# Compress networks with the blocks as the stationary side, in split halves, and one product for both groups' compressed scores

### What is the reference?

```python
def compress(x, pe, w1, w2):
    B, S, G, dh = x.shape
    nc = (S - CMP_LEN) // CMP_STRIDE + 1
    idx = np.arange(nc)[:, None] * CMP_STRIDE + np.arange(CMP_LEN)[None, :]
    blk = x[:, idx] + pe[None, None, :, None, :]
    blk = blk.transpose(0, 1, 3, 2, 4).reshape(B, nc, G, CMP_LEN * dh)
    return jax.nn.silu(blk @ w1) @ w2
...
        sc = jnp.einsum('bqghd,bcgd->bqghc', qb, kc).astype(jnp.float32) * scale
```

### What was edited?

The blocks, padded from 30 to 32 columns, are split into a high and a low half that lie side by side (64 columns) and become the stationary side. The compress weights pass through the ring as split units like all others, four row blocks of 256 columns to a unit, right behind chunk kvb (keys) and chunk dk (values). Per row block one matmul takes the 64 columns against the high weights and one the 32 high columns against the low weights. The result lies in rows 0 to 31 and 32 to 63; it is copied out, and four products with a stacked identity add the two parts and turn them. The compressed keys lie on a diagonal of two blocks, so one product serves both groups' heads: four per query tile instead of eight. `split` takes the rows per slab and per unit as arguments. Declarations of semaphores and buffers are left out here.

```diff
                         empty(t)
                     yield
+
+    def rows(self, name, kv):
+
+        units = self.plan.chunks[name]["units"]
+        self.low_through(units[0]["index"] + SPLIT_UNITS - 1)
+        self.turns["aux"] += 1
+        self.tenant(6 + self.turns["aux"] % 2, "hidden_rows", kv)
+        for u in units:
+            self.low_through(u["index"])
+            assert self.lows > u["index"]
+            self.add("mm_rows", u["index"], 1)
+            self.low_through(u["index"] + SPLIT_UNITS)
+            self.tick()
+        self.add("hidden_rows", kv)
...
     projections = {"kva": (O_KC, 3 * KV), "dq": (O_DQ, DIFF_W), "kvb": (O_VS, 3 * KV + N_GATES),
                    "dk": (O_DK, DIFF_W), "nq": (O_NQ, NSA_W), "dv": (O_DV, DIFF_W)}
+    cmp_after = {"kvb": "k", "dk": "v"}
     for i, (name, (c0, n)) in enumerate(projections.items()):
         plan.split(name, w_in, c0, n, i % 2, "u")
-        if name in ("dk", "nq"):
-            kv = "k" if name == "dk" else "v"
-            w1 = io[f"cmp_{kv}_w1"][0].rearrange("(j p) n -> p j n", p=P)
-            plan.raw(f"cmp_{kv}", [w1[:, 0:CMP_J // 2, :], w1[:, CMP_J // 2:CMP_J, :]])
+        if name in cmp_after:
+            plan.split(f"cmp_{cmp_after[name]}", io[f"cmp_{cmp_after[name]}_w1"][0], 0, HID, None, "blocks",
+                       per_slab=CMP_J // 2, per_unit=4)
     for i in range(4):
...
                 tt.put_off(5, tt.in_bank, "tr", "sources_T")
                 tt.put_off(8, tt.add, "compress_blocks")
+                tt.put_off(16, tt.add, "split_blocks")
             if name == "kvb" and t == 1:
...
     for name in projections:
-        if name in ("dk", "nq"):
-            kv = ("dk", "nq").index(name)
-            tt.put_off(4, lambda kv=kv: (tt.in_bank("aux", "hidden", kv),
-                                         [tt.release(i) for i in plan.chunks["cmp_" + "kv"[kv]]["slabs"]]))
         if name == "dv":
             tt.put_off(4, tt.in_bank, "aux", "compressed")
         tt.run(name, empty_projection(name))
+        if name in cmp_after:
+            kv = "kv".index(cmp_after[name])
+            tt.rows(f"cmp_{cmp_after[name]}", kv)
+            tt.put_off(2, tt.in_bank, "aux", "hidden", kv)
...
         sinT = mb("sin", [P, NT, 2, HALF])
         x2T = mg[:, 0, D:2 * D].rearrange("p (g v t) -> p g v t", g=G, v=2)
-        blk = mg[:, 1, D:D + 2 * CMP_J * G * NC].rearrange("p (v j c) -> p v j c", v=2, j=CMP_J)
+        blk = mg[:, 1, D:D + 2 * CMP_J * 32].rearrange("p (v j c) -> p v j c", v=2, j=CMP_J)
+        hidden_rows = mb("cmp_hidden_rows", [64, 2, HID])
+        both_parts = mb("sum_of_both_parts", [64, G * NC])
         hv4 = mb("cmp_hidden_spread", [P, G, KH, HPG, CPAD])
         vbd = mb("cmp_v_blocks", [P, G, HPG, DH])
         cmp_f = mb("cmp_small", [P, 2, 2 * KH * G * NC])
-        kcd = mb("cmp_kT", [P, NC])
+        kcd = mb("cmp_kT", [P, G, 16])
         pc = mb("cmp_probs", [P, NT, NSA_H, CPAD])
...
                     ada_i, part = map(int, ada_of[old])
                     sync.wait_ge(*ada_added[ada_i, 4 * part + 3])
-                elif old >= 0 and old in cmp_of:
-                    sync.wait_ge(*hidden_summed[cmp_of[old]])
                 elif old >= 0:
...
                     transposes([pj[:, t, c:c + KV] for c in (O_KS, O_KW) for t in range(NT)], in_bank(*step), step)
+                elif kind == "mm_rows":
+                    u, _ = key
+                    unit = plan.units[u]
+                    kv = "kv".index(unit["chunk"][-1])
+                    if unit["opens"]:
+                        for old in vacant("hidden_rows", kv):
+                            tensor.wait_ge(*old)
+                        tensor.wait_ge(*blocks_low[kv])
+                    tensor.wait_ge(*highs[u])
+                    tensor.wait_ge(*lows[u])
+                    _, w_high, w_low = unit_parts(u)
+                    bank = in_bank("hidden_rows", kv).ap
+                    for j in range(unit["kn"]):
+                        both = blk_split[kv][:, unit["k0"] + j, :, :]
+                        start, stop = unit["opens"] and j == 0, unit["closes"] and j == unit["kn"] - 1
+                        tensor.matmul(bank[0:64, 0:HID], both, w_high[:, j, :], start=start, stop=False, skip_group_check=True)
+                        last = tensor.matmul(bank[0:32, 0:HID], both[:, 0, :], w_low[:, j, :], start=False, stop=stop,
+                                             skip_group_check=True)
+                    last.then_inc(products.up((u, 1)), 1)
+
                 elif kind == "hidden":
                     for old in vacant(*step):
                         tensor.wait_ge(*old)
-                    tensor.wait_ge(*blocks_ready[kv])
-                    slabs = plan.chunks["cmp_" + "kv"[kv]]["slabs"]
-                    for i in slabs:
-                        tensor.wait_ge(*slab_landed(i))
+                    tensor.wait_ge(*emptied("hidden_rows", kv))
                     hid = in_bank(*step).ap[:, 0:hid_n].rearrange("p (m c) -> p m c", m=KH)
                     for m_ in range(KH):
-                        for j in range(CMP_J):
-                            w1 = slab_view(slabs[j // (CMP_J // 2)])[:, j % (CMP_J // 2), m_ * P:(m_ + 1) * P]
-                            last = tensor.matmul(hid[:, m_, :], w1, blk[:, kv, j, :], start=j == 0, stop=j == CMP_J - 1)
+                        last = tensor.matmul(hid[:, m_, :], hidden_rows[:, kv, m_ * P:(m_ + 1) * P], both_parts[:, :],
+                                             start=True, stop=True)
                     last.then_inc(hidden_summed.up(kv), 1)
...
                             tensor.wait_ge(*emptied("heads_T", "nq", t))
                     bank = in_bank(*step).ap
-                    for h in range(NSA_H):
-                        lanes = slice((h // HPG) * DH, (h // HPG + 1) * DH)
-                        if h == HPG:
-                            tensor.wait_ge(*cmp_scored[q, 0])
-                        last = tensor.matmul(bank[:, h * 16:h * 16 + NC], nqT[lanes, h % HPG, rows(q)], kcd[lanes, :],
-                                             start=True, stop=True)
-                        if h % HPG == HPG - 1:
-                            last.then_inc(cmp_scored.up((q, h // HPG)), 1)
+                    for j in range(HPG):
+                        last = tensor.matmul(bank[:, j * 32:(j + 1) * 32], nqT[:, j, rows(q)], kcd[:, :, :], start=True,
+                                             stop=True)
+                    last.then_inc(cmp_scored.up(q), 1)
...
                         in_bank(*step).semaphore, 1)
+                elif kind == "split_blocks":
+                    for kv in range(2):
+                        scalar.wait_ge(*blocks_ready[kv])
+                        copy(blk_split[kv][:, :, 0, :], blk[:, kv, :, :]).then_inc(blocks_high.up(kv), 1)
+
+                elif kind == "hidden_rows":
+                    kv, = key
+                    scalar.wait_ge(*chunk_done("cmp_" + "kv"[kv], 1))
+                    copy(hidden_rows[:, kv, :], in_bank(*step).ap[0:64, 0:HID]).then_inc(in_bank(*step).semaphore, 1)
+
                 elif kind == "hidden":
...
                 elif kind == "compressed":
                     scalar.wait_ge(*compressed_summed[0])
-                    copy(kcd[:, :], in_bank(*step).ap[:, 0:NC]).then_inc(kcd_ready.up(0), 1)
+                    scalar.wait_ge(*cmp_zeroed[0])
+                    for g in range(G):
+                        lanes = slice(g * DH, (g + 1) * DH)
+                        last = copy(kcd[lanes, g, 0:NC], in_bank(*step).ap[lanes, 0:NC])
+                    last.then_inc(kcd_ready.up(0), 1)
...
                         last = v.tensor_copy(x2T[DH:P, g, :, 0:T - 1], src[g * DH:(g + 1) * DH, :, 1:T])
                     last.then_inc(in_bank(*step).semaphore, 1)
+
+                elif kind == "split_blocks":
+                    for kv in range(2):
+                        v.wait_ge(*blocks_high[kv])
+                        v.tensor_tensor(blk_split[kv][:, :, 1, :], blk[:, kv, :, :], blk_split[kv][:, :, 0, :].bitcast(F32),
+                                        ALU.subtract).then_inc(blocks_low.up(kv), 1)
...
                     q, = key
                     bank = in_bank(*step)
-                    sc = bank.ap[:, 0:NSA_H * 16].rearrange("p (h c) -> p h c", h=NSA_H)[:, :, 0:NC]
+                    sc = bank.ap[:, 0:NSA_H * 16].rearrange("p (j g c) -> p g j c", j=HPG, g=G)
                     p_, s8 = pc[:, q, :, 0:NC], small[:, 16 + 16 * q:24 + 16 * q]
-                    v.wait_ge(*cmp_scored[q, G - 1])
+                    v.wait_ge(*cmp_scored[q])
                     if q == 0:
                         v.wait_ge(*cmp_zeroed[0])
                         v.wait_ge(*angles_landed.full)
-                    v.tensor_tensor(p_, sc, each_head(cmp_add[:, q, :]), ALU.add).then_inc(bank.semaphore, 1)
+                    for g in range(G):
```

(30 more changed lines are left out.)

### What did one profiled run look like?

One profiled execution on the slowest core, in us unless ns is written; L12 is line 12 of the kernel. 1 busy time (PEld: TensorE's weight loads), 2 busy tenths in 40 slices (PEclk: granted clock), 3 DMA queues, 4 the chain that ended last, 5 costly groups with the idle time before them and its releaser, 6 DMA issues.

```text
span 785.4 us, 9549 instructions
## 1 busy us (share of the span) xinstructions
PE 736.2 (94%) x3559; PEld 601.1 (77%) x3559; DVE 503.7 (64%) x745; ACT 374.9 (48%) x607; POOL 89.8 (11%) x118
## 2 busy tenths in 40 slices
PE   4899999999999999999999978899798999999996
PEld 3798988777777778888887757697576888888885
DVE  5754356655568778787576776857678766444534
ACT  4642255555673645445345444543453546534431
POOL 2441000110040200000000030001102122100000
PEclk9998799999999999999999999999999999999998
DMA  9866452313344688676777576563433984554411
GB/s 326 271 214 204 132 201 56 107 54 107 108 146 176 215 318 300 242 265 226 231 268 258 210 205 225 177 241 113 157 107 106 346 296 141 183 206 163 168 53 53
DMA packets 78717, 148.73 MB, mean 189 GB/s; under 512 B 3284, under 2 KB 13824, under 8 KB 78544
## 3 DMA queue, kind: packets, MB, share of 16 engines
q1 hardware_dynamic: 76464, 142.85, 52.4%
q0 software_dynamic: 1776, 4.58, 2.2%
q10 hardware_dynamic: 432, 0.70, 0.3%
HBM read 147.07 MB, written 1.05 MB: 189 GB/s over the span
## 4 chain that ended last, share of the span: by engine, by line
PE 73%; DVE 12%; ACT 5%; issue 4%; DMA 3%; POOL 2%; SPq 0%; DVEq 0%; ACTq 0%; POOLq 0%
PE bank L975 20%; PE bank L977 20%; PE bank L976 20%; DVE weights_low L1632 5%; PE bank L948 3%; PE bank L1048 2%; ACT weights_high L1277 2%; PE bank L1090 2%; DMA raw_weights<-in_w_in 1%; DMA raw_weights<-in_w_gate 1%; PE bank L1131 1%; PE bank L1168 1%; DVE ada_acc L1853 1%; DVE uT_low L1637 1%; PE bank L1092 1%
## 5 line engine op out<-in xcount | busy, mean ns | idle before, releaser
L1632 DVE TENSOR_TENSOR weights_low<-raw_weights,weights_high 128x1024 fp32r<-128x1024 f32 (+4 forms) x222 | 259.9, 1183 | 165.4 <-ACT weights_high L1277 161.1
L1277 ACT ACTIVATE weights_high<-raw_weights 128x1024 fp32r<-128x1024 f32 (+4 forms) x222 | 224.3, 1020 | 155.9 <-PE bank L977 149.0
L975 PE MATMUL bank<-weights_high,uT_high 128*128 128x512 f32 (+4 forms) x672 | 269.1, 400 | 13.6 <-DVE uT_low L1637 6.3
L977 PE MATMUL bank<-weights_low,uT_high 128*128 128x512 f32 (+4 forms) x672 | 257.4, 383 | 0.0
L976 PE MATMUL bank<-weights_high,uT_low 128*128 128x512 f32 (+4 forms) x672 | 257.0, 382 | 0.0
L975 PEld LDWEIGHTS bank<-weights_high,uT_high 128*128 128x128 f32 x672 | 128.3, 191 | 40.3 <-issue 14.1
L977 PEld LDWEIGHTS bank<-weights_low,uT_high 128*128 128x128 f32 x672 | 128.3, 191 | 24.2
L976 PEld LDWEIGHTS bank<-weights_high,uT_low 128*128 128x128 f32 x672 | 128.4, 191 | 22.1 <-issue 2.2
L975 PE MATMUL bank<-weights_high,hidden_high 128*128 128x512 f32 x216 | 86.5, 400 | 0.5 <-DVE weights_low L1632 0.5
L977 PE MATMUL bank<-weights_low,hidden_high 128*128 128x512 f32 x216 | 85.7, 397 | 0.0
L976 PE MATMUL bank<-weights_high,hidden_low 128*128 128x512 f32 x216 | 84.9, 393 | 0.0
(11 more groups left out here) (252 smaller groups left out, 612.1 us busy)
## 6 DMA issues: line engine op xcount, KB each, us to landing
raw_weights<-in_w_ff SPq DMA_DIRECT2D x32, 1024.0 KB, 5.5
raw_weights<-in_w_in SPq DMA_DIRECT2D x24, 1024.0 KB, 6.1
raw_weights<-in_w_ada SPq DMA_DIRECT2D x24, 1024.0 KB, 7.4
raw_weights<-in_w_gate SPq DMA_DIRECT2D x10, 1024.0 KB, 5.5
raw_weights<-in_w_up SPq DMA_DIRECT2D x10, 1024.0 KB, 5.4
raw_weights<-in_w_down SPq DMA_DIRECT2D x10, 1024.0 KB, 5.8
raw_weights<-in_w_out SPq DMA_DIRECT2D x8, 1024.0 KB, 5.1
raw_weights<-in_w_in SPq DMA_DIRECT2D x4, 528.0 KB, 6.2
```

The lines of the kernel that those rows point to most:

```text
L975: tensor.matmul(dst, xh, wh, start=start, stop=False)
L977: last = tensor.matmul(dst, xh, wl, start=False, stop=stop)
L1277: return scalar.activation(dst, src, ACT.Copy, **scaled)
L1632: v.tensor_tensor(w_low, src, w_high.bitcast(F32), ALU.subtract).then_inc(lows.up(u), 1)
```

### How fast was the old version?

| What | Value |
|---|---|
| Time, median of 3 runs | 788.94 us (786.42 to 792.47) |
| Profiled execution: its time, its span | 786.77 us, 785.4 us |
| Busy share of the span | PE 94%, VectorE 64%, ScalarE 48%, GpSimd 11% |
| 35 to 55 us | PE 19.79 of 20.00 us, VectorE 14.69, ScalarE 12.43, GpSimd 10.35, granted clock 1.00, DMA share 0.54 |
| 55 to 66 us | PE 11.00 of 11.00 us, VectorE 0.98, granted clock 0.77 |
| 82 to 92 us | PE 10.00 of 10.00 us, VectorE 2.63, granted clock 0.52 |
| GpSimd clears `cmp_probs` (512 elements per lane) | 0.47 us, at 39.81 us |
| TensorE idle before the transposes at 46.50 us | 0.21 us, until GpSimd's rotation of dq |

### What happened to the run time?

The edit saved 1.0% of the run time.

| | before | changed |
|---|---|---|
| Time, median | 786.42 us (785.06 to 792.47) | 778.48 us (775.71 to 785.84) |
| Profiled execution: its time, its span | 786.77 us, 785.4 us | 784.0 us, 782.7 us |

The ratio is 0.9897, with a 95% interval of 0.9873 to 0.9920: about 1% faster, or 7.9 us by the medians.

What follows compares the result with a forecast made beforehand. TensorE was taken to bound the kernel between about 35 and 125 us. Of 26.2 us removed, 16.8 stayed net of added products; waits gave back about 6, leaving 10.7: 778.2 us predicted, range 772.5 to 785.

Steps and rivals of the forecast that it cites:

- The work taken from TensorE: Compress networks: 8.89 and 10.48 us of old products go; 64 matmuls of 256 columns at 0.12 us, 7.7 us, plus 0.6 us summing.
- the low clock behind the old products: After each compress network, 512-column matmuls cost 0.43 us instead of 0.23 for about 2.7 us; some 1.35 us lost each time.
- The wait for the split blocks: Before the first compress product, TensorE idles some 2.9 us for one high, one low and a block subtraction queued behind kvb.
- VectorE's pace in the chunks behind: A compress unit occupies TensorE 0.96 us, VectorE's split 1.18 us; chunks behind start late, perhaps 2 us in all.
- GpSimd's clearings ahead of dq's rotation: Before dq's second rotation, GpSimd clears 1,024 more elements per lane while TensorE already waits: about 1.2 us.
- the way to the other side: Narrow stationary sides run products at low clock, 14 us; with VectorE behind, 787 us; no separate chance, within 1% got 0.21.
- the term of the compressed scores: Two query tiles' compressed scores: 4.1 us of old rows removed, eight score products of about 1.1 us added.

### Why the forecast time held, and why its sum did not

Main cause of the outcome: the compress products shrink on TensorE, which bounds that stretch, from 19.4 us to 7.5 us, and nearly half of what this could save is lost again to waits for split operands, and to a lower clock behind the longest of them. With the same work in another order, two units of a projection and then two compress units, each compress chunk inside the next projection and not ahead of it, the trace shows TensorE waiting for VectorE nowhere between 40 and 100 us: the stretch from dq's first product to the first attention scores takes 68.14 us instead of 74.33 in the changed kernel and 81.04 before, and the kernel 772.4 us instead of about 778.5. The ring of split weights is four units deep, and a compress chunk uses each unit only once; that this depth is what makes the splits late is argued, since no run changed it.

Point by point:

- The work taken from TensorE was sized right. Forecast: 0.12 us for a product of 256 columns, and an end to the low clock behind the old products, in all 13.8 us less for the compress networks. Measured: products 0.12 us apart, a granted clock of 1.00, and 12.9 us less over the stretch in alternating order, where TensorE runs through. Swapping the sides alone, with f32 products of raw weights and nothing split, takes 7.09 us per network and saves 6.0 us of the stretch.
- The wait for the split blocks was forecast at 2.9 us and took 3.15. That it could be bought off by an earlier place in the queue seemed plausible and fell: with the blocks split four steps earlier TensorE waits 1.04 and 2.41 us for halves of weights instead, and the time stays (778.9 us). Without the low halves of the compress weights the 2.4 us before dk remain, so VectorE's load is only a part of it. In that trace the buffer for dk's first unit was free by 52.7 us, and ScalarE came to it at 55.93 us, after other compress units and the emptying of kvb: what stands ahead in the queues is the rest.
- Two terms were too large: 2 us for VectorE's pace in the chunks behind (0.9 measured in the trace, 0.71 and 0.16), and 1.2 us for GpSimd's clearings ahead of dq's rotation (TensorE's wait grew from 0.21 to 0.62 us, in other traces with the same clearings to as much as 1.1).
- A term was missing: shortly after 3.15 us of idle the compress products run at the lower of TensorE's two clocks (1.2 instead of 2.4 GHz; granted clock 0.53 from 56 to 59 us), 0.21 us apart, for about fifteen products, 1.4 us. The forecast had the low clock only as the way to the other side, for the whole of the products. Idle and clock make 5.4 us of the 6.2 that the alternating order wins back; the other 0.8 us are not assigned.
- The step that failed most is the term of the compressed scores: 4.1 us away, 1.1 us added, a gain of 3.0 us. An f32 product of 32 columns is recorded as two passes through TensorE (eight for a tile's four products), so a tile takes 0.97 us and not 0.55; and of the 2.4 us that the two tiles save, 1.1 turn into a longer wait for the copied-out probabilities (1.62 us instead of 0.48 with the old scores). At similar granted clocks the new scores are worth 1.0 to 1.2 us.

So the gain is 6.7 us from the compress stretch (7.7 forecast) and 1.0 to 1.2 from the scores (3.0 forecast), close to the 7.9 us between the medians, against 10.7 us forecast. The time still came out at 778.5 us where 778.2 was forecast, and that was luck: the kernel before was taken at 788.94 us, the median of three executions, and over eleven its median is 786.42, which cancels most of the difference. A right time is no proof of a right sum.

### What carries over to other kernels?

Count what a chunk needs per refill of a ring and not only per kernel: a compress chunk keeps TensorE busy for 3.8 us, and the splitting of the next four units takes VectorE 4.8 us (four at 1.2). Alternating with chunks that use each unit twice, with each compress chunk inside the next projection, hid the same splitting (778.5 us to 772.4). When an earlier place in a queue removes one wait, look at the next instruction that waits before counting the gain. And before splitting an operand into halves, time the plain swap of sides: here f32 with raw weights was as fast (779.2 us) as halves in a bad order.

### What did the runs show of the hardware?

GpSimd and VectorE shut each other out, and which of them loses can differ between executions of the same program. In the execution of 784.0 us a subtraction of 816 elements per lane, which otherwise takes 1.0 us, took 4.29: it began with GpSimd's eight additions and ended 0.9 us after them. In the next trace of the same kernel the subtraction took 1.05 us, and GpSimd's additions 4.10 us instead of 3.27. The alternating kernel showed the slow pattern once too, with 4.30 us, in an execution of 778.5 us against a median of 772.9. The Trainium skill, "SBUF — State Buffer", section "SBUF: two separate sides", says that the two share a port pair as an exclusive lock that the first to start holds for the whole instruction, when VectorE reads two operands from SBUF and GpSimd reads there too. The trace agrees that one side is shut out, but VectorE's wait went over a whole row of eight instructions, not one.

The slow pattern went with the clock some microseconds earlier. In the executions profiled here in which the granted clock was 0.68 or 0.79 between 28 and 36 us, the four kvb subtractions took 5.3 to 8.1 us in all; in those at 1.00 there they took 3.9 to 4.4 us. A slower start of dq may shift the two engines against each other; that the clock is what decides was not tested by itself.

With GpSimd's clearings moved to the start, a VectorE operation with a single tile as operand took 3.19 us instead of 0.25: it ended at 28.69 us, when GpSimd's five clearings (26.21 to 28.64 us) were done. GpSimd's issue of a DMA stood just ahead of them, from 25.50 us, so that the clearings alone held it up is likely but not shown.
